# x of the PEER dot products kept in two PSUM banks, and a v ring of nine slots

## What was changed

`px` becomes a PSUM tensor of two banks. The banks of front and tail go from six to four, with new lists of uses; a few products of the mixer's two halves are issued in another order to fit (`MakT`, `MrbT`, `MrkT`, `U0`). The SBUF of `px` becomes a ninth slot of `vring`; slots are counted through all experts of all blocks, and GpSimd waits for the readers of the two experts that lie nine places back.

```diff
-NU, NV = 8, 8
+NU, NV = 8, 9
...
+def number(i, n, j):
+    return (i - 1) * HK + n * UNIT + j
+def v_slot(i, n, j):
+    return number(i, n, j) % NV
+def v_filled(i, n, j):
+    return 16 * (number(i, n, j) // NV + 1)
...
 HALF = lambda g: {
-    3 * g: [f"aT{g}", f"rT{g}", f"MakT{g}"] + [f"TXt{g}{m}" for m in range(1, LEVELS)] + [f"SR{g}0", f"dS{g}1"],
-    3 * g + 1: [f"bT{g}", f"MT{g}", f"MrbT{g}"] + [f"TX{g}{m}" for m in range(1, LEVELS - 1)] + [f"U1{g}", f"dS{g}0", f"Y{g}"],
-    3 * g + 2: [f"kT{g}", f"M{g}", f"X{g}1", f"X{g}2", f"MrkT{g}", f"X{g}3", f"X{g}4", f"U0{g}", f"X{g}5", f"WT{g}", f"SR{g}1"],
+    2 * g: [f"aT{g}", f"kT{g}", f"MT{g}", f"MakT{g}"] + [f"{kind}{g}{m}" for m in range(1, LEVELS) for kind in ("X", "TXt")] + [f"WT{g}", f"SR{g}0", f"SR{g}1", f"Y{g}"],
+    2 * g + 1: [f"bT{g}", f"rT{g}", f"M{g}", f"MrbT{g}", f"TX{g}1", f"TX{g}2", f"MrkT{g}", f"TX{g}3", f"TX{g}4", f"U0{g}", f"U1{g}", f"dS{g}0", f"dS{g}1"],
 }
...
-    0: _IN[0] + HALF(0)[0] + _OUT[0],
-    1: _IN[1] + HALF(0)[1] + _OUT[1],
-    2: ["sh0", "spatial"] + HALF(0)[2] + _Q[2],
-    3: ["sh1", "loraT", "g_lora"] + HALF(1)[3] + _Q[3],
-    4: ["sh2", "w_lora", "cum"] + HALF(1)[4] + _Q[4],
-    5: ["sh3", "a_lora", "pl"] + HALF(1)[5] + _Q[5],
+    0: _IN[0] + ["sh2", "w_lora", "cum"] + HALF(0)[0] + _OUT[0] + _Q[0],
+    1: _IN[1] + ["a_lora", "pl"] + HALF(0)[1] + _OUT[1] + _Q[1],
+    2: ["sh0", "sh3", "g_lora"] + HALF(1)[2] + _Q[2],
+    3: ["sh1", "loraT", "spatial"] + HALF(1)[3] + _Q[3],
...
-        bank = [ctx.enter_context(nc.psum_tensor(f"bank{k}", [P, 512], F32)) for k in range(6)]
+        bank = [ctx.enter_context(nc.psum_tensor(f"bank{k}", [P, 512], F32)) for k in range(4)]
+        px = ctx.enter_context(nc.psum_tensor("peer_x", [P, D], F32))
...
-        px = sb("px", [P, D])
...
             def gather_v(i, n, j):
-                s = n % 2 * UNIT + j
-                if j % 2 == 0 and (not isinstance(i, int) or i > 1 or n >= 2):
-                    old = (n - 2) % UNITS
-                    if j in pe_experts(old) or j + 1 in pe_experts(old):
-                        gp.wait_ge(sig("vpe_used"), summed(pe_experts, i, n - 2, j + 1))
-                        settle(gp)
-                    if j in ve_experts(old) or j + 1 in ve_experts(old):
-                        gp.wait_ge(sig("vve_used"), summed(ve_experts, i, n - 2, j + 1))
-                        settle(gp)
+                s = v_slot(i, n, j)
+                if j % 2 == 0:
+                    old = [k for k in (number(i, n, j) - NV, number(i, n, j + 1) - NV) if k >= 0]
+                    for who, used in ((pe_experts, "vpe_used"), (ve_experts, "vve_used")):
+                        if any(k % UNIT in who(k % HK // UNIT) for k in old):
+                            last = old[-1]
+                            gp.wait_ge(sig(used), summed(who, last // HK + 1, last % HK // UNIT, last % UNIT))
+                            settle(gp)
                 gp.indirect_dma_start(vring[:, s, :], None, peer_v, expert_rows(n, j)).then_inc(sig(f"v{s}_full"), 16)
...
             def sum_v(i, n, j):          # TensorE, and VectorE in the same way
-                s = n % 2 * UNIT + j
+                s = v_slot(i, n, j)
...
-                pe.wait_ge(sig(f"v{s}_full"), 16 * ((i - 1) * (UNITS // 2) + n // 2 + 1))
+                pe.wait_ge(sig(f"v{s}_full"), v_filled(i, n, j))
```

More of the change, by code:

```diff
@@ L105 @@
 HALF = lambda g: {
-    3 * g: [f"aT{g}", f"rT{g}", f"MakT{g}"] + [f"TXt{g}{m}" for m in range(1, LEVELS)] + [f"SR{g}0", f"dS{g}1"],
-    3 * g + 1: [f"bT{g}", f"MT{g}", f"MrbT{g}"] + [f"TX{g}{m}" for m in range(1, LEVELS - 1)] + [f"U1{g}", f"dS{g}0", f"Y{g}"],
-    3 * g + 2: [f"kT{g}", f"M{g}", f"X{g}1", f"X{g}2", f"MrkT{g}", f"X{g}3", f"X{g}4", f"U0{g}", f"X{g}5", f"WT{g}", f"SR{g}1"],
-}
[L110 to L113, removed]
+    2 * g: [f"aT{g}", f"kT{g}", f"MT{g}", f"MakT{g}"] + [f"{kind}{g}{m}" for m in range(1, LEVELS) for kind in ("X", "TXt")] + [f"WT{g}", f"SR{g}0", f"SR{g}1", f"Y{g}"],
+    2 * g + 1: [f"bT{g}", f"rT{g}", f"M{g}", f"MrbT{g}", f"TX{g}1", f"TX{g}2", f"MrkT{g}", f"TX{g}3", f"TX{g}4", f"U0{g}", f"U1{g}", f"dS{g}0", f"dS{g}1"],
+}
+SETUP_USES = {0: ["s_sk"], 1: ["s_ws0"], 2: ["s_ws1"], 3: ["s_vec"]}
+TAIL_USES = {0: ["t_xT0", "gate0"], 1: ["t_xT1", "gate1"], 2: ["t_pT", "ple0"], 3: ["ple1"]}
 _IN = {b: [f"xT{b}"] + [f"win{c}" for c in range(6) if c % 2 == b] for b in (0, 1)}
@@ L116 @@
 _Q = {2 + b: [f"q{g}" for g in range(PAIRS) if g % 2 == b] for b in (0, 1)}
-_Q |= {4 + b: [f"sc{g}" for g in range(PAIRS) if g % 2 == b] for b in (0, 1)}
+_Q |= {b: [f"sc{g}" for g in range(PAIRS) if g % 2 == b] for b in (0, 1)}
 FRONT_USES = {
-    0: _IN[0] + HALF(0)[0] + _OUT[0],
-    1: _IN[1] + HALF(0)[1] + _OUT[1],
-    2: ["sh0", "spatial"] + HALF(0)[2] + _Q[2],
-    3: ["sh1", "loraT", "g_lora"] + HALF(1)[3] + _Q[3],
-    4: ["sh2", "w_lora", "cum"] + HALF(1)[4] + _Q[4],
-    5: ["sh3", "a_lora", "pl"] + HALF(1)[5] + _Q[5],
+    0: _IN[0] + ["sh2", "w_lora", "cum"] + HALF(0)[0] + _OUT[0] + _Q[0],
+    1: _IN[1] + ["a_lora", "pl"] + HALF(0)[1] + _OUT[1] + _Q[1],
+    2: ["sh0", "sh3", "g_lora"] + HALF(1)[2] + _Q[2],
+    3: ["sh1", "loraT", "spatial"] + HALF(1)[3] + _Q[3],
 }
 SAMPLE_USES = {
-    0: _IN[0] + _OUT[0], 1: _IN[1] + _OUT[1], 2: _Q[2], 3: ["loraT", "g_lora"] + _Q[3],
-    4: ["w_lora"] + _Q[4], 5: ["a_lora"] + _Q[5] + ["eT"],
+    0: _IN[0] + ["w_lora"] + _OUT[0] + _Q[0], 1: _IN[1] + ["a_lora"] + _OUT[1] + _Q[1],
+    2: ["g_lora"] + _Q[2], 3: ["loraT"] + _Q[3] + ["eT"],
 }
@@ L622, in peer_sample @@
                 for t in range(NS):
-                    sp.dma_start(vring[:, t, :], xn2_s[t].partition_broadcast(P)).then_inc(sig(f"sxt{t}_loaded"), 16)
+                    sp.dma_start(vring[:, v_slot(NB + 1, 0, t), :], xn2_s[t].partition_broadcast(P)).then_inc(sig(f"sxt{t}_loaded"), 16)
             def nothing(i):
@@ L737, in peer_sample @@
                     gp.wait_ge(sig("sxt_used"), t + 1)
-                    gp.indirect_dma_start(vring[:, t, :], None, peer_v, bass.IndirectOffsetOnAxis(ap=sidx[:, t:t + 1], axis=0)).then_inc(sig(f"v{t}_full"), 16)
+                    s = v_slot(NB + 1, 0, t)
+                    gp.indirect_dma_start(vring[:, s, :], None, peer_v, bass.IndirectOffsetOnAxis(ap=sidx[:, t:t + 1], axis=0)).then_inc(sig(f"v{s}_full"), 16)
             def nothing(i):
@@ L942, in half @@
                 product("M", A, B)
-                yield f"h{g}_TT"
+                yield f"h{g}_TI"
                 product("MakT", K, A)
-                yield f"h{g}_TI"
-                product("MrbT", B, R)
                 v = xm[:, 2 * DA:3 * DA]
@@ L949, in half @@
                     yield f"h{g}_merge{m}"
+                    if m == 1:
+                        product("MrbT", B, R)
+                    if m == 3:
+                        product("MrkT", K, R)
+                    if m == 5:
+                        after_read(pe, i, f"MakT{g}")
+                        heads4(i, f"U0{g}", lambda b, h, hh: mm(hv(b, h), hd(MakT[g], h), hv(v, hh), start=True, stop=True), g)
                     pe.wait_ge(sig(f"CT{g}_ready"), (LEVELS - 1) * i + m)
@@ L955, in half @@
                         heads4(i, f"TX{g}{m}", lambda b, h, hh: mm(hd(b, h), hd(TTg, h), hd(XXg, h), start=True, stop=True), g)
[L956 to L960, removed]
                 yield f"h{g}_solve"
@@ L1058, in peer_sample @@
                 for t in range(NS):
-                    pe.wait_ge(sig(f"v{t}_full"), 16 * (NB * (UNITS // 2) + 1))
+                    s = v_slot(NB + 1, 0, t)
+                    pe.wait_ge(sig(f"v{s}_full"), v_filled(NB + 1, 0, t))
                     for c in range(2):
-                        last = mm(acc[c][0:NS, :], sdg[:, t, :], vring[:, t, c * 512:(c + 1) * 512], start=(t == 0), stop=(t == NS - 1))
+                        last = mm(acc[c][0:NS, :], sdg[:, t, :], vring[:, s, c * 512:(c + 1) * 512], start=(t == 0), stop=(t == NS - 1))
                 last.then_inc(sig("sample_summed"), 1)
@@ L1175, in front @@
                     has_read(i, "pl", fn(PL[:, :, :].rearrange("p h q -> p (h q)"), b[0:64, 0:2 * H], ACT.Exp))
-                    act.wait_ge(sig("bank4_read"), count(i, "cum")[1] + 1)
+                    act.wait_ge(sig("bank0_read"), count(i, "cum")[1] + 1)
                     act.sem_inc(sig("exps_ready"), 1)
@@ L1230, in half @@
                     evac(i, f"X{g}{m}", XX[g], 512)
-                    if m == 4:
+                    if m == 5:
                         evac(i, f"U0{g}", sms[g][:, 0, :], 256)
@@ L1626, in half @@
                         keep("MrbT")
+                    if m == 3:
+                        keep("MrkT")
                     yield f"h{g}_update{m}"
@@ L1636, in half @@
                         tt(h4(CTg), h4(MT[g]), mask(m_level[:, m + 1, :]), ALU.mult).then_inc(sig(f"CT{g}_ready"), 1)
-                    if m == 2:
-                        keep("MrkT")
                 STg = ST[:, 4 * g:4 * g + 4, :]
```

(6 more changed lines are left out.)

## What the kernel has to compute

```python
def peer_ffn(h, wq, subkeys, U, V):          # T tokens, D = 1024, 16384 experts
    q = (xt @ wq).reshape(T, 8, 2, 128)
    sc = einsum('thcd,cnd->thcn', q, subkeys)
    ...                                       # top 16 of 128 + 128 keys, then top 16 of the sums:
    ...                                       # eidx (T, 128) experts of each token, gate (T, 128)
    def block(x_b, e_b, g_b):                 # 128 tokens
        u_rows = take(U, e_b, axis=0)         # 128 x 128 rows of 4 KB
        act = gelu(einsum('tkd,td->tk', u_rows, x_b)) * g_b
        v_rows = take(V, e_b, axis=0)
        return einsum('tk,tkd->td', act, v_rows)
```

## Where the time went without the edit

| | |
|---|---|
| median of 3 runs | 4033.65 us (4009.45 to 4044.3) |
| profiled execution's span | 4024.8 us |
| PE busy (TensorE) | 2989.4 us, 74% |
| DVE busy (VectorE) | 3012.1 us, 75% |
| ACT busy (ScalarE) | 865.8 us, 22% |
| POOL busy (GpSimd) | 2400.1 us, 60% |
| DMA | 1399.43 MB, mean 348 GB/s |

### Profiler output for the unedited kernel

The page is one execution under the profiler, slowest core; times in us unless marked ns, Lnnn a source line. Parts: engine busy times, 40 slices in busy tenths (PEclk is TensorE's granted clock), DMA queues, the critical chain, the costliest instruction groups (busy, mean ns, idle before and its releaser), DMA issues. The chain is left out here.

```text
span 4024.8 us, 39323 instructions
## 1 busy us (share of the span) xinstructions
PE 2989.4 (74%) x11794; PEld 1697.2 (42%) x11794; DVE 3012.1 (75%) x6485; ACT 865.8 (22%) x1753; POOL 2400.1 (60%) x2129
## 2 busy tenths in 40 slices
PE   6757787678786788778777778688777878653875
PEld 3743455236532455236532455236432555211531
DVE  2458886788578986888678976888578975888582
ACT  2111212231121312221131211231131211220112
POOL 1017775577556775577556765577556765575550
PEclk9879899998989899989999999989998899986678
DMA  5069999999999999999999999999999999998975
GB/s 165 32 232 404 348 367 396 399 371 361 373 359 416 349 377 378 386 365 364 389 373 416 341 381 356 386 360 354 387 378 416 336 376 361 377 352 296 352 279 198
DMA packets 453858, 1399.43 MB, mean 348 GB/s; under 512 B 44130, under 2 KB 55682, under 8 KB 453651
## 3 DMA queue, kind: packets, MB, share of 16 engines
q0 software_dynamic: 297216, 1082.26, 69.9%
q1 hardware_dynamic: 156434, 314.66, 21.1%
HBM read 1386.84 MB, written 9.93 MB: 347 GB/s over the span
## 5 line engine op out<-in xcount | busy, mean ns | idle before, releaser
L700 POOL DMA_INDIRECT uring<-in_peer_u_dram,eidx x1024 | 1196.2, 1168 | 929.6 <-issue 528.3
L712 POOL DMA_INDIRECT vring<-in_peer_v_dram,eidx x1024 | 1172.2, 1145 | 596.1 <-PE peer_acc L1038 302.1
L1038 PE MATMUL peer_acc<-vring,dg 128*128 128x512 f32 x2368 | 1229.6, 664 | 353.9 <-ACT dg L1086 324.3
L1737 DVE CUSTOM_DVE_ANT_0 uring<-uring,px 128x1024 f32<-128x1024 f32 x1024 | 1240.1, 1222 | 64.2 <-DMA uring<-in_peer_u_dram,eidx 39.7
L1038 PEld LDWEIGHTS peer_acc<-vring,dg 128*128 128x128 f32 x2368 | 477.0, 213 | 946.7 <-issue 541.1
L795 PE MATMUL bank<-wbuf,xT 128*128 128x512 f32 (+3 forms) x1440 | 665.0, 605 | 210.4 <-DMA wbuf<-in_w_in_dram 134.2
L1730 DVE SCALAR_TENSOR_TENSOR accv<-vring,pact,accv 128x1024 f32<-128x1024 f32 x424 | 545.5, 1287 | 73.8 <-issue 70.4
L795 PEld LDWEIGHTS bank<-wbuf,xT 128*128 128x128 f32 (+1 forms) x1440 | 258.7, 189 | 604.3 <-issue 268.7
L900 PE MATMUL bank<-xT,wbuf 128*128 128x128 f32 (+1 forms) x2304 | 293.9, 285 | 53.9 <-DMA wbuf<-in_peer_wq_dram 51.5
L900 PEld LDWEIGHTS bank<-xT,wbuf 128*128 128x128 f32 x2304 | 286.0, 205 | 78.6 <-DMA wbuf<-in_peer_wq_dram 63.5
L1086 ACT ACTIVATE dg<-ident,pact 128x128 f32<-128x128 f32 x592 | 200.4, 392 | 483.4 <-DVE pact L1718 483.0
(11 more groups left out here) (296 smaller groups left out, 3199.5 us busy)
## 6 DMA issues: line engine op xcount, KB each, us to landing
wbuf<-in_w_in_dram SPq DMA_DIRECT2D x198, 512.0 KB, 11.6
wbuf<-in_peer_wq_dram SPq DMA_DIRECT2D x144, 512.0 KB, 9.5
wbuf<-in_w_out_dram SPq DMA_DIRECT2D x72, 512.0 KB, 10.6
wbuf<-in_ple_gate_w_dram SPq DMA_DIRECT2D x72, 512.0 KB, 7.0
uring<-in_peer_u_dram,eidx POOLq DMA_INDIRECT x1024, 7.6
vring<-in_peer_v_dram,eidx POOLq DMA_INDIRECT x1024, 7.8
wbuf<-in_ple_w_dram SPq DMA_DIRECT2D x18, 512.0 KB, 10.7
ms<-in_shift_mu_dram SPq DMA_DIRECT2D x9, 896.0 KB, 10.5
```

The costliest lines, as they stand in the source:

```text
L700: gp.indirect_dma_start(uring[:, s, :], None, peer_u, expert_rows(n, j)).then_inc(sig(f"u{s}_full"), 16)
L712: gp.indirect_dma_start(vring[:, s, :], None, peer_v, expert_rows(n, j)).then_inc(sig(f"v{s}_full"), 16)
L1038: last = mm(acc[c][:, :], dg[:, n % 2, at, :], vring[:, s, c * 512:(c + 1) * 512], start=(n + at == 0), stop=(n == UNITS - 1 and j == pe_e ...
L1737: v.tensor_tensor_reduce(out=uring[:, s, :], in0=uring[:, s, :], in1=px[:, :], scale=1.0, scalar=0.0, op0=ALU.mult, op1=ALU.add, accum_out ...
```

## On the chip

Change in run time: +0.31%.

The changed kernel takes 4050.86 us (median of 20 runs, 4030.78 to 4062.78); the kernel before, in 20 runs, 4037.3 us (4009.45 to 4062.11). The ratio is 1.0031, with a 95% interval of 1.0017 to 1.0046: slower by about 13 us, which is little but clear of the noise. The profiled execution spans 4050.0 us.

A forecast was written before the change was run, and what follows sets the result against it. No single engine was taken to bound the kernel: VectorE is nearly full mid-iteration, but waits for TensorE and ScalarE around block hand-overs. Gaining 45 to 60 us and giving back 15 to 25 netted about 33 us: 4000 us, range 3925 to 4075.

The forecast's parts named there:

- The dot product's own time should stay: VectorE's dot product with one operand read from PSUM: 1024 elements should again cost about 1222 ns.
- About 470 us of GpSimd's time may go: GpSimd's gathers beside dot products: mean falling from 1.168 to 0.94 us over 2048 gathers, about 470 us.
- A third to a half of 138 us of VectorE's idle time: VectorE's idle time before dot products and v sums: late gathers coming earlier would save 45 to 60 us.
- A ninth slot is worth little: GpSimd's v gathers: could start one expert earlier, but mostly wait for the same TensorE sum; no size in us given.
- copying x into PSUM and the new bank waits give back 15 to 25 us: Copies of x and TensorE's waits with four banks in place of six: a loss of 15 to 25 us.
- strongest way to the slower side: Front's products wait in four banks, delaying VectorE's stages 8 us an iteration over nine: 4100 us; slower by over 1%: 0.16.

## Afterwards

### Why the forecast of a gain was wrong

**The outcome.** The change measured 1.0031 (1.0017 to 1.0046) of the time before, 4050.86 against 4037.3 us, where a gain of 0.8% to 4000 us had been forecast. It is the sum of a loss and two gains. The change issues four small products of TensorE in the mixer (`MakT`, `MrbT`, `MrkT`, `U0`) later than before, an order that the four-bank layout was written with. This costs 1.24% (run by itself on six banks: 4079 us against 4030). The two missing banks themselves add nothing that can be measured (order and four banks: 1.0135, against 1.0124). With x in PSUM as well the ratio is 1.0080, so this gives back 0.55%, and with the ninth slot, which is the whole change, it is 1.0031, so this gives back 0.49%. The main cause of the slowdown is the order, and one product in it above all: with `MrbT` issued one stage earlier again, and all else of the change kept, the kernel took 4013 us, 0.9958 of the time before (0.9937 to 0.9979).

**"The dot product's own time should stay": right.** 1222 ns before, 1215 ns with x in PSUM. (The row that the forecast named, 684 ns for 512 elements with a PSUM operand, doubles to 1368 ns; what it does show is that such a sum is no slower than one with both operands in SBUF, 692 ns.)

**"About 470 us of GpSimd's time may go": half of it went.** The forecast read a hold-up of GpSimd's gathers by a dot product with two SBUF operands, and took it all away. The gathers' busy time fell from 1196.2 + 1172.2 to 1057.2 + 1078.2 us, 233 us less. The mechanism was right. In the timelines from 700 to 3460 us, sorted by the VectorE instruction that had started last and still ran as a gather began, a gather beside a dot product took 1.49 us in the mean before (460 of them) and 0.94 us after (418). But beside a v sum by VectorE, whose inputs both still lie in SBUF, the mean went from 1.05 us (285) to 1.33 us (310). What changed there is when the gather begins: before, 127 of the 285 began over 1.1 us into the 1.29 us sum and took 0.94 us; after, only 40 of the 310 did. One that begins 0.8 to 0.9 us into the sum took 1.20 us in both kernels. The Trainium skill, page "SBUF — State Buffer", section "Who interferes with whom", says that a VectorE instruction with two SBUF inputs contends with a GpSimd instruction that reads SBUF, and one with at most one SBUF input, outside the two-port modes, does not; the 0.94 us beside the dot product with a PSUM operand agrees, as does the 1.33 us beside the sum. The forecast term took the shortest gather as the new mean of all, and the u gathers' 1168 ns as the old mean of the v gathers too, which was 1145 ns.

**"A third to a half of 138 us of VectorE's idle time", put at 45 to 60 us: near in size, in part by luck.** (A half would be 69 us.) x in PSUM and the ninth slot together are worth 1.04%, about 42 us, by the runs. But only a part of it comes from where the forecast looked. The idle time before dot products and v sums did fall by 43.8 us (138.0 to 94.2), yet 17.3 us of that are there already with the new order and four banks alone (120.7 us), and only 26.5 us came with x in PSUM (22.5 us) and the ninth slot (4.0 us). What more the two bring lies elsewhere, such as TensorE's waits for v rows (32.5 to 7.3 us).

**"A ninth slot is worth little": wrong.** It is worth 0.49%, about 20 us, nearly as much as x in PSUM. The forecast's reason was that a v gather mostly waits for the same one of TensorE's sums, with eight slots or nine. Over the whole run, with x in PSUM, GpSimd's wait for these sums fell from 361.7 us (eight slots) to 307.3 us (nine).

**The step that failed: "copying x into PSUM and the new bank waits give back 15 to 25 us".** The copies cost 3.8 us (6.3 to 10.1 us for eight). The term that was mis-sized is the other, 54 us by the run with order and banks alone (1.0135), and it was also put down to the wrong thing: the new banks were given a price, and the new issue order none. The forecast looked for waits on a bank's reuse, on TensorE's side, where there is slack. The loss is on VectorE's side and has little to do with how many banks there are: VectorE's waits for the products at one line went from 4.6 us to 69.1 us (84.9 us with the order alone), since a product is now issued in the very stage whose VectorE part reads it, behind whatever TensorE stands at just then. The forecast did name, as its strongest way to the slower side, that VectorE's stages come later, with 4100 us. But it held the four banks to be the reason, took it as the unlikely case, and did not look at which products lose their lead, though the change's own description names them.

**What stays open.** How the other 0.7% of the order's 1.24% is shared by `MakT`, `MrkT` and `U0` was not tried, nor the whole old order on four banks. That x in PSUM gains through the shorter gathers rests on the traces: the waits for gathered rows fall (41.1 to 26.9 us for u rows on VectorE, 32.5 to 8.7 us for v rows on TensorE), and the operations that it touches change by little (the dot products' 6.6 us less, the copies' 3.8 us more). VectorE's wait for TensorE's last sum in the tail rises with it from 56.5 to 72.2 us; why was not taken apart. The first iteration, with no experts in it, ended 11.2 us later in the profiled execution (272.8 to 284.0 us); TensorE's granted clock also differs there (0.94 and 0.82 in the stretch from 100 to 150 us). With `MrbT` early again it ended at 275.2 us, so most of this may be the order too, by single profiles.

Open too is the part of TensorE's clock. In the 20 runs of the changed kernel the time falls by about 24 us for each 0.01 more of mean granted clock. Its mean was 0.883 in the runs of the order alone and 0.890 in those of the kernel before beside them. By that slope, an estimate, about 17 of the 50 us go along with the clock. Whether the lower clock follows from the added waits or adds to the time by itself, no run here separates.

### What to carry to other kernels

Where engines run fixed programs side by side, with stages of several streams mixed, the lead with which a product is issued ahead of the stage that reads it can be worth more than the bank it lies in, as it was here: a diff that re-sorts buffers should be read for every product that loses its lead. A gain in one place (GpSimd 231 us less busy) says nothing of the time; what counts is the idle time of the engine that sets the pace, split by what it waits for. When parts of a change pull different ways, build them up one at a time: here the four parts, each put on top of those before it, were +1.24, +0.1, -0.55 and -0.49%, and one moved line made of the sum a gain.

### What the runs showed of the hardware

An indirect DMA's issue on GpSimd took 0.94 us where VectorE ran nothing (233 in the kernel before, from 700 to 3460 us), and it was held up by VectorE instructions with two SBUF inputs: 1.49 us in the mean where it began beside such a dot product, 0.94 us beside the same one with an operand in PSUM. The hold-up goes by how much of the VectorE instruction is left when the gather begins. Beside a v sum of 1.29 us it was 1.93 us for a gather that began 0.1 to 0.2 us into it, 1.20 us at 0.8 to 0.9 us and 0.96 us over 1.1 us into it (means of the changed kernel). Not expected was that the hold-up moves on: with the dot products out of its way, the mean beside the remaining sums rose from 1.05 to 1.33 us, as more gathers began early in one: 94 of 310 began 0.1 to 0.7 us into it, against 20 of 285. Those that began in the sum's first 0.1 us are an exception: 0.94 us in the mean before (70), 1.09 us after (49). Copying 128x1024 float32 into PSUM takes 1225 ns, against 778 ns into SBUF (medians of eight).
